# An RWKV-7 mixer cut into three token groups and run between the expert-gather steps of a two-layer decoder, with ScalarE and VectorE taking each part in the step in which TensorE makes it

## The edit

The 36 units of both layers become one unbroken row of steps on each engine. The mixer of layer 1 is cut into three token groups (tokens 0 to 127, 128 to 255, the 32 samples), and each group into labelled parts. A table (`pace`) says which parts lie at which step of a window of eight units (128 steps): group 0 in units 8 to 15, group 1 in 16 to 23, the samples in 24 to 31. On each engine `Weave.at_step` issues the parts due right behind that engine's own share of the step; the offset between the engines (`lag`) is 0 on all three. Every group loads the mixer's matrices and the layer's query matrix again, twelve tiles of 2.1 MB and some smaller ones. The conditioning products of both layers now all stand ahead of the first gather, in turn with the convolution's products. The rings have five buffers per table, seven where the mixer's storage is not in use. The loops are written out.

```diff
 UNITS = 18
-RING = 8
-WRING = 4
+SLOTS = DEPTH * UNITS
 BANKS = 4
...
+BASE, EXTRA = 5, 2
+FRING, WRING = 4, 3
+ADA_TILES = [(layer, j) for layer in range(DEPTH) for j in range(12)]
...
+NM_ACT = {5: 3, 6: 2, 9: 1, 10: 0, 13: 2, 16: 2, 19: 2}
+NM_ACT_S = {5: 2}
+WINDOW_AT, WINDOW_SLOTS = (8, 16, 24), 8
+FINAL_AT, FINAL_SLOTS = (32, 34), 2
...
+    else:
+        norms = [[], []]
+        for q in range(2):
+            norms[q] = [(f"gn{q}{i}", 0, 0.8) for i in range(6)] + [(f"ty{q}", 1, 1.1), (f"gt{q}", 0, 1.2)]
+        for q in range(2):
+            late = norms[0] if q else []
+            for i in range(NM_STEPS):
+                s.append((f"nm{q}_{i}", 2, 5.5 if i == 1 else 1.4))
+                if i >= 3:
+                    s += late[:1]
+                    late = late[1:]
...
+def pace(stages, steps):
+
+    total, done, limits = sum(s[2] for s in stages), 0.0, []
+    ends = []
+    for s in stages:
+        done += s[2]
+        ends.append(done)
+    for t in range(steps):
+        limits.append(sum(e <= total * (t + 1) / (steps - 3) + 1e-9 for e in ends))
+    return limits
+
...
+PACE = {("m", g): pace(MIXER[g], 16 * WINDOW_SLOTS) for g in range(3)}
...
+class Weave:
+
+
+    def __init__(self, key, gen):
+        self.key, self.gen = key, gen
+        self.order, self.limits, self.begin = ORDER[key], PACE.get(key, ()), BEGIN.get(key, SLOTS)
+        self.at = 0
+        self.step()
+
+    def step(self):
+        label = next(self.gen, None)
+        at = len(self.order) if label is None else self.order[label]
+        assert at >= self.at, (self.key, label)
+        self.at = at
+
+    def upto(self, limit):
+        while self.at < min(limit, len(self.order)):
+            self.step()
+
+    def at_step(self, u, k, lag):
+        t = (u - self.begin) * TOPK + k
+        if 0 <= t < len(self.limits):
+            if t == len(self.limits) - 1:
+                self.upto(len(self.order))
+            elif t >= lag:
+                self.upto(self.limits[t - lag])
+
+    def finish(self):
+        self.upto(len(self.order))
+
+
...
+    def place(slots, prevs, last, j, wide):
+        allowed = range(BASE + EXTRA if wide else BASE)
+        best = min(allowed, key=lambda s: (last.get(s, -1), s))
+        slots[j], prevs[j] = best, last.get(best)
+        last[best] = j
+
+    for s in range(-1, SLOTS):
+        wide = 1 <= s < WINDOW_AT[0] or s > WINDOW_AT[2]
+        for k in range(TOPK):
+            if s >= 0:
+                place(v_slot, v_prev, v_last, s * TOPK + k, wide)
+            if s + 1 < SLOTS:
+                place(u_slot, u_prev, u_last, (s + 1) * TOPK + k, wide)
+    return u_slot, u_prev, v_slot, v_prev
+
+
+U_SLOT, U_PREV, V_SLOT, V_PREV = slot_tables()
...
+        for g in range(3):
+            n = 0
+            for name in ("wr", "wk", "wv"):
+                for j in range(2):
+                    tile(f"{name}{j}.{g}", n % WRING, GROUP[f"{name[1]}p{4 * j}.{g}"])
+                    n += 1
+            tile(f"l1.{g}", 0, GROUP[f"lm2.{g}"], 3)
+            tile(f"l2.{g}", 1, GROUP[f"l25.{g}"], 3)
+            for j in range(2):
+                tile(f"wo{j}.{g}", j, GROUP[f"wo{4 * j}.{g}"])
+            for j in range(4):
+                tile(f"q{j}.{g}", (2 + j) % WRING, GROUP[f"q{4 * j}.{g}"])
+
...
+                def part(name, wname, rhs, m):
+                    w = load_wait(f"{wname}{m // 4}.{g}") if m % 4 == 0 else wtile(f"{wname}{m // 4}.{g}")
+                    stage, j = f"{name}{m - m % 4}.{g}", m % 4
+                    o = group(stage) if j == 0 else ps[:, GROUP[stage] % BANKS, :]
+                    for k in range(DC):
+                        ins = pe.matmul(o[:, j * n:(j + 1) * n], w[:, k, j * P:(j + 1) * P], rhs[:, k, :], start=(k == 0), stop=(k == DC - 1))
+                    if j == 3:
+                        done(ins)
+
+                yield "nrm"
...
+                        for step in range(NM_STEPS):
+                            yield f"nm{q}_{step}"
+                            products(q, step)
...
-            experts(0)
-            norm(2)
-            ada("ad4")
-            rwkv()
-            turn_keys(1)
-            experts(1)
-            norm(4)
...
+            weaves = [Weave(("m", g), mixer(g)) for g in range(3)] + [Weave(("f", t), last(t)) for t in range(3)]
+            for u in range(SLOTS):
+                layer, lu = u // UNITS, u % UNITS
+                tile = 3 * layer + lu // 8
+                acc = 4 + 2 * (tile % 2)
+                first, final = lu in (0, 8, 16), lu in (7, 15, 17)
+                if first and tile >= 2:
+                    pe.wait_ge(s_tile, tile - 1)
+                for k in range(TOPK):
+                    pe.wait_ge(s_scaled, u * TOPK + k + 1)
+                    rows = RV[V_SLOT[u * TOPK + k]]
+                    for c in range(DC):
+                        m = pe.matmul(ps[:, acc + c // 4, c % 4 * P:(c % 4 + 1) * P], rows[:, c * P:(c + 1) * P], ident[:],
+                                      start=(first and k == 0 and c % 4 == 0), stop=(final and k == TOPK - 1), is_transpose=True,
+                                      skip_group_check=True)
+                    m.then_inc(s_vdone, 1)
+                    for w in weaves:
+                        w.at_step(u, k, 0)
+            weaves[5].finish()
...
+                def squarings(q, step):
+                    to = NM_ACT if g < 2 else NM_ACT_S
+                    for par in range(2):
+                        T = (NT if g < 2 else NTS[0:n])[:, par]
+                        copy(f"nm{q}_{step}.{g}", par, T[:, to[step]], lambda o: o[0:n, 0:4 * n].rearrange("p (h t) -> p h t", h=4))
...
+                        for step in range(NM_STEPS):
+                            if step in NM_ACT:
+                                yield f"nm{q}_{step}"
+                                squarings(q, step)
...
+            weaves = [Weave(("m", g), mixer(g)) for g in range(3)] + [Weave(("f", t), last(t)) for t in range(3)]
+            for u in range(SLOTS):
+                e = u % 2
+                if u + 2 < SLOTS:
+                    for g in range(3):
+                        if u + 2 == UNITS + 8 * g:
+                            for i in range(4 if g < 2 else 1):
+                                taken(f"sc{i}.{g}")
+
+                    act.wait_ge(s_sel, u * NSEL + NSEL)
+                    act.activation(SCUR[:, e].rearrange("p a k -> p (a k)"), SCALL[:, (u + 2) % UNITS, :], ACT.Copy).then_inc(s_scur, 1)
+                gelu(u, 1)
+                for k in range(TOPK):
+                    if k == 10 and u + 1 < SLOTS:
+                        gelu(u + 1, 0)
+                    if k == 13 and u + 2 < SLOTS:
+                        gate_exp(u + 2)
+                    if k % 8 == 0:
+                        act.wait_ge(s_coef, u * 2 + k // 8 + 1)
+                    j = u * TOPK + k
+                    act.wait_ge(v_land[V_SLOT[j]], V_LAND[j])
+                    act.activation(RV[V_SLOT[j]], RV[V_SLOT[j]], ACT.Copy, scale=CF[:, e, k:k + 1]).then_inc(s_scaled, 1)
+                    for w in weaves:
+                        w.at_step(u, k, 0)
+            weaves[5].finish()
...
+                            if step not in NM_ACT:
+                                yield f"nm{q}_{step}"
+                                products(q, step)
...
+            weaves = [Weave(("m", g), mixer(g)) for g in range(3)] + [Weave(("f", t), last(t)) for t in range(3)]
+            for u in range(SLOTS):
+                chosen = choose(u + 2) if u + 2 < SLOTS else iter(())
+                for k in range(TOPK):
+                    if k == 2 and u in (18, 26, 34):
+                        tile_out({18: 2, 26: 3, 34: 4}[u])
+                    if k == 3:
+                        coef(u, 1)
+                    if u + 1 < SLOTS:
+                        if k == 8:
+                            v_indices(u + 1)
+                        for g in range(3):
+                            if k == 0 and u + 1 == UNITS + 8 * g:
+                                for i in range(2):
+                                    gone(f"hr{i}.{g}")
+                        z_of(u + 1, k)
+                        if k == 14:
+                            coef(u + 1, 0)
+                    for _ in range(2 * (1 <= k < 7) + (k == 7)):
+                        next(chosen, None)
+                    for w in weaves:
+                        w.at_step(u, k, 0)
...
+                    get_v(u, k)
+                    if u + 1 < SLOTS and (u > 0 or k >= BASE):
+                        get_u(u + 1, k)
```

More of the change, by code:

```diff
@@ L95 @@
     _n += _count
+for _kind, _all in (("m", MIXER), ("f", FINAL)):
+    for _g in range(3):
+        for _name, _count, _ in _all[_g]:
+            if _count:
+                GROUP[f"{_name}.{_g}"] = _n
+                _n += _count
+def pace(stages, steps):
[7 more added lines that the diff above has]
+    return limits
@@ L235, in build @@
```

(277 more changed lines are left out.)

2267 lines of the change are left out of this document (1114 added, 1153 removed).

## The program it belongs to

```python
def wkv_scan(r, w, k, v, a, b, s0):
    def step(S, inp):
        rt, wt, kt, vt, at, bt = inp
        sa = jnp.einsum('bhij,bhj->bhi', S, at)
        S = S * wt[:, :, None, :] + sa[..., None] * bt[:, :, None, :] + vt[..., None] * kt[:, :, None, :]
        return S, jnp.einsum('bhij,bhj->bhi', S, rt)
...
def rwkv_mixer(...):
    xr, xw, xk, xv, xa, xg = [h + xx * mix[i] for i in range(6)]
    r, k, v = xr @ wr, xk @ wk, xv @ wv
    # decay, a and g by two small matrices each; normed kk; bonus
    y, S = wkv_scan(r_h, decay, k_h, v_h, -kk, kk * a_h, s0)
    # group norm over heads, bonus, gate
    return (y * g) @ wo, h[:, -1], S, v_first

def peer_ffn(h, wq, k1, k2, u_tab, v_tab):
    q = (h @ wq).reshape(-1, PEER_HEADS, D_QUERY)
    # top 16 of 128 keys in each half, then top 16 of the 256 sums: eidx, gate
    z = gelu(einsum('cd,chkd->chk', h, u_tab[eidx]))
    return einsum('chk,chkd->cd', gate * z, v_tab[eidx])

for i in range(DEPTH):
    x = x + gt_m * mixer(modulate(rmsnorm(x, g_mix[i]), sh_m, sc_m))
    x = x + gt_f * peer_ffn(modulate(rmsnorm(x, g_ffn[i]), sh_f, sc_f), ...)
return rmsnorm(x, g_final), states
```

## Baseline

| | |
|---|---|
| time, median of 3 runs | 2699.94 us (2698.42 to 2711.16) |
| profiled execution: its own time, its span | 2708.42 us, 2706.7 us |
| busy TensorE, VectorE, ScalarE, GpSimd | 1991.5, 1382.9, 1032.4, 1311.4 us |
| bytes moved by DMA, mean rate | 717.42 MB, 265 GB/s |
| start up to the gathers, 0 to 270 us | DMA busy share 0.65, 232 GB/s |
| gathers of layer 1, 1880 to 2690 us | DMA busy share 0.96, 363 GB/s |

### Profiler output for the unedited kernel

One profiled execution on the slowest core, in us unless ns is written; L12 is line 12 of the kernel. 1 busy time (PEld: TensorE's weight loads), 2 busy tenths in 40 slices (PEclk: granted clock), 3 DMA queues, 4 the chain that ended last, 5 costly groups with the idle time before them and its releaser, 6 DMA issues.

```text
span 2706.7 us, 32207 instructions
## 1 busy us (share of the span) xinstructions
PE 1991.5 (74%) x10179; PEld 1593.8 (59%) x10179; DVE 1382.9 (51%) x3386; ACT 1032.4 (38%) x1308; POOL 1311.4 (48%) x1216
## 2 busy tenths in 40 slices
PE   6998866666666666699489998879666666666667
PEld 3676745555545554576289887657555555555555
DVE  1032665656665655232862443735656565656552
ACT  2201344454544444513212111211555444544545
POOL 2000577777787777400000000004777777777774
PEclk8899965655655555799689888979655555565656
DMA  9843799999999999743200000444999999999996
GB/s 357 293 157 122 274 352 357 359 364 362 378 333 354 383 369 387 299 141 123 79 9 1 1 1 10 109 144 168 336 373 383 355 382 361 382 376 371 370 379 246
DMA packets 242655, 717.42 MB, mean 265 GB/s; under 512 B 39673, under 2 KB 45057, under 8 KB 242557
## 3 DMA queue, kind: packets, MB, share of 16 engines
q0 software_dynamic: 165888, 604.05, 59.6%
q1 hardware_dynamic: 62212, 105.00, 11.1%
q10 hardware_dynamic: 14456, 7.06, 1.0%
HBM read 712.38 MB, written 3.65 MB: 265 GB/s over the span
## 4 chain that ended last, share of the span: by engine, by line
PE 36%; issue 19%; DMA 18%; POOL 15%; DVE 6%; ACT 5%; POOLq 1%; ACTq 0%; DVEq 0%; SPq 0%
POOL ARENA L1871 15%; PE ps L557 14%; DMA ARENA<-in_peer_v,CURV 12%; PE ps L646 5%; PE ps L774 5%; DMA ARENA<-in_peer_u,CURU 4%; ACT ARENA L1114 2%; PE ps L534 1%; PE ps L756 1%; DMA W<-in_w_ada 1%; PE ps L520 1%; PE ps L510 1%; PE ps L619 1%; DVE ARENA L1609 1%; DVE W L1721 1%
## 5 line engine op out<-in xcount | busy, mean ns | idle before, releaser
L646 PE MATMUL ps<-ident,ARENA 128*128 128x128 f32 x4608 | 1030.4, 399 | 564.8 <-ACT ARENA L1114 561.8
L646 PEld LDWEIGHTS ps<-ident,ARENA 128*128 128x128 f32 x4608 | 832.6, 209 | 762.6 <-ACT ARENA L1114 750.1
L1871 POOL DMA_INDIRECT ARENA<-in_peer_u,CURU x576 | 623.4, 1082 | 1170.4 <-DVE ARENA L1424 978.6
L1449 DVE SCALAR_TENSOR_TENSOR ARENA<-ARENA 128x1024 f32<-128x1024 f32 x576 | 702.6, 1224 | 576.0 <-DMA ARENA<-in_peer_u,CURU 574.2
L1114 ACT ACTIVATE ARENA<-ARENA,CF 128x1024 f32<-128x1024 f32 x576 | 659.3, 1146 | 792.5 <-DMA ARENA<-in_peer_v,CURV 789.9
L1871 POOL DMA_INDIRECT ARENA<-in_peer_v,CURV x576 | 672.1, 1167 | 188.9 <-issue 166.8
L557 PE MATMUL ps<-H,W 128*128 128x288 f32 x1024 | 256.7, 415 | 3.0 <-DVEq L1800 2.8
L557 PEld LDWEIGHTS ps<-H,W 128*128 128x128 f32 x1024 | 198.9, 195 | 58.8 <-DVEq L1800 3.0
L967 ACT ACTIVATE W<-ps 128x512 f32<-128x512 f32 (+2 forms) x97 | 55.8, 577 | 231.4 <-PE ps L774 171.4
L967 ACT ACTIVATE ARENA<-ps 128x512 f32<-128x512 f32 (+4 forms) x106 | 55.0, 541 | 201.7 <-PE ps L557 85.2
L774 PE MATMUL ps<-W 128*128 128x128 f32 (+1 forms) x1088 | 127.6, 282 | 0.1
(11 more groups left out here) (282 smaller groups left out, 1617.3 us busy)
## 6 DMA issues: line engine op xcount, KB each, us to landing
W<-in_w_ada SPq DMA_DIRECT2D x24, 2048.0 KB, 12.9
W<-in_peer_wq SPq DMA_DIRECT2D x8, 2048.0 KB, 8.2
W<-in_conv_w_in SPq DMA_DIRECT2D x6, 2048.0 KB, 15.4
ARENA<-in_peer_u,CURU POOLq DMA_INDIRECT x576, 6.2
ARENA<-in_peer_v,CURV POOLq DMA_INDIRECT x576, 6.2
W<-in_conv_w_out SPq DMA_DIRECT2D x2, 2048.0 KB, 7.9
W<-in_rwkv_wr SPq DMA_DIRECT2D x2, 2048.0 KB, 26.7
W<-in_rwkv_wk SPq DMA_DIRECT2D x2, 2048.0 KB, 10.2
```

Source lines behind the costliest of these rows:

```text
L646: m = pe.matmul(ps[:, acc + c // 4, c % 4 * P:(c % 4 + 1) * P], RVV[:, k % RING, c * P:(c + 1) * P], ident[:], start=(first and k == 0 and ...
L1449: v.scalar_tensor_tensor(RU[:, k % RING, :], RU[:, k % RING, :], 1.0, h, ALU.mult, ALU.mult, accum_out=ZB[:, e, k:k + 1]).then_inc(s_z, 1)
L1871: pool.indirect_dma_start(ring[:, k % RING, :], None, tab, bass.IndirectOffsetOnAxis(ap=idx[:, k:k + 1], axis=0)).then_inc(landed[k % RING ...
```

## Timing with the edit

Slower: a run takes 1.8% more time than it did.

The changed kernel takes 2755.24 us (median of 10 runs, 2737.55 to 2779.16) against 2704.64 us (10 runs, 2694.80 to 2712.33) for the kernel before: 1.0184 times as long, 95% interval 1.0151 to 1.0216. The slowest of its ten runs (2779.16 us) counts as slow and is left out of the ratio. It was predicted to be some 290 us faster.

The account below looks back on a forecast made before the run. Transfers (at least 3.4 us) and ScalarE's circle (about 4.5 us) were to bound window steps, 4.0 us on average. Start 305, plain steps 553, windows 1536 and tail 15 us sum to 2410 us, range 2190 to 2620 us.

Parts of the forecast that it names:

- this circle: Window steps at offset 0: ScalarE scales, TensorE turns and makes the part, ScalarE empties two banks, then scales again; about 4.5 us.
- the mixer would go under the transfers: Mixer stretch, some 660 us with DMA busy only 0.21: the change removes it and puts its work under the transfers.
- The start: Before the steps: 270 us plus an estimated 35 us for conditioning products that move there, 305 us.
- the plain steps: Outside the windows: 192 steps at 2.88 us, 553 us; a tail of about 15 us comes on top.
- the other side: Windows: dependent head products put two or three parts in one step, VectorE is waited for; 4.9 us, about 2755 us.
- the price of a step in which ScalarE has a part: Windows: about 4.5 us for such a step, estimated as half of the steps; 4.0 us average over all window steps.
- the transfers' 3.4 us: Windows: 0.21 MB of loads beside a step's 1.05 MB at 364 GB/s make a step take at least 3.4 us.
- the rule of the estimate: Window steps: half hold a ScalarE part of eight matmuls, 1.0 us; a few hold two that depend on each other.

## Looking back

### Why the prediction was wrong

The change wove a recurrent mixer, cut into three token groups, between the steps in which expert rows are gathered; TensorE, ScalarE and VectorE each take their share of a mixer part in the same step. It was forecast to drop from 2700 to 2410 us and came out at 2755 us, 1.8% slower than before. In the kernel before ScalarE scales no gathered rows for 768 us while the mixer runs; the change closes that gap, but the 384 steps that now carry the mixer (the windows) cost 823 us more than as many plain steps of 2.79 us would.

**The main cause of the loss is that ScalarE takes its share in the step in which TensorE makes it.** With ScalarE alone moved one step behind TensorE the kernel took 2416.64 us, with ScalarE and VectorE moved 2401.88 us, with VectorE alone moved 2756.04 us. So one step of distance on one engine is worth some 340 us, and it turns a loss of 1.8% into a gain of 11%. The other parts of the change (token groups, weights loaded three times, rings of five buffers, conditioning products at the front) are in all of these kernels and cost less than the weaving saves.

**How it works.** ScalarE takes its instructions in the order of the program, and it also scales the gathered rows that TensorE turns in every step. With no distance it scales, waits for TensorE to turn those rows and make the part, empties the banks, and only then scales the next rows, which TensorE waits for. In the windows where mixer and gathers run together TensorE stood 177 times and 417 us in front of rows not yet scaled; with both engines one step behind it was 74 times and 148 us. Where ScalarE's part needs VectorE's part of the same step the single wait is longer: one decay exponential kept ScalarE 7.12 us and TensorE 8.66 us. But there are few such waits, and the distance did not remove them: at that line ScalarE waited 24.0 us in the windows without distance and 25.8 us with both engines one step behind.

**What the prediction had right.** It named this circle and let it run through ScalarE. It held that the mixer would go under the transfers: it did, no long stretch is left with idle DMA engines. The start and the plain steps came out as summed, within 45 us each (336 us for 305, 526 for 568); the start by two errors that nearly cancel, since the kernel before scales its first rows at 332 us and not at 270, and the moved conditioning products added 4 us and not 35. It even named the time of the other side, 4.9 us a step and about 2755 us, but as the unlikely case, and that the number fits is in part luck: it was to come from several parts in one step and from waiting for VectorE. The 138 steps with one ScalarE part took 6.2 us already, against 6.7 us for the 39 with more, and moving VectorE alone gained nothing.

**The step that failed is the price of a step in which ScalarE has a part, and in it TensorE's share.** The prediction put such a step at 4.5 us, in half of the window's steps, with the transfers' 3.4 us for the others (1.26 MB at 364 GB/s are 3.46 us, so this was rounded a little low): 4.0 us on average. By the parts' table and the times between turnings in the trace, ScalarE has a part in 177 of the 384 steps, near the half assumed; those took 6.3 us on average (1116 us), the other 207 took 3.8 us (778 us), of which TensorE was busy 3.4. Together that is 4.93 us a step. In the 6.3 us TensorE was busy 4.0 us and idle 2.3 us. The 4.5 us had 2.1 us for TensorE (turning 1.09, part 1.0) and 2.4 us for ScalarE's scaling and emptying: the wait has the size that the prediction gave it, TensorE's share is nearly twice as long. With both engines one step behind, the 177 steps take 4.3 us (3.4 busy, 0.9 idle) and the other 207 stay near 3.8 us (3.85): the whole gain lies in the steps in which ScalarE has a part.

Three things made TensorE's share too small:

- The part was priced at eight matmuls of 0.12 us, 1.0 us. The trace shows two records for each f32 product that isn't a turning: sixteen records, 1.95 us. The count of 1024 records in the row used for the price said so already, since the program makes 512 such products. The Trainium skill, "FP8 and Floating Point Precision", TensorE Precision Notes, says that true FP32 takes four passes through the array. The trace has only the two records and shows no passes, so no run here bears the four out.
- One part of eight records in each step was the rule of the estimate. The steps with a ScalarE part held 16.7 records on average besides the turning, and over all 384 steps TensorE was busy 3.66 us a step. In the state updates three of four parts are ScalarE's and each needs the one before: steps with such parts took 9.4 us, 5.2 us with the engines one step behind (27 steps of the two prompt windows).
- The waits lowered TensorE's clock. In the first window it was granted 0.77 of full speed on average, a mix of its two levels (1.2 and 2.4 GHz), and 0.87 with both engines one step behind; over the three windows the same instructions were busy 1404 us and 1242 us. So the idle time that the waits made (178 us of the difference) was paid nearly a second time in slower products (162 us). The Trainium skill, "TensorE: Matmul & The Clock Gate", Part 1, says that a gate passes half of the clock's pulses unless the engine has been busy. The rows of the prompt windows agree in direction. Those of the samples' window do not: from 1980 to 2100 us TensorE was busy 110 of 120 us, with products of 32 columns, at a granted clock of 0.50.

**The rivals that fell.** One is that TensorE's added work made the windows long. It did grow. The mixer's and queries' projections, done for 128, 128 and 32 tokens instead of 288, are busy 362 us; before, the records of the same kind at 288 columns came to about 0.25 us each, and the new 2304, three times as many, cost 0.16 us each, so on average a third of the columns costs nearly two thirds of the time. But with half of these products left out the kernel still took 2649.63 us in one run, 106 us less, and one step of distance gained more than three times as much with all of them in place. The other is that rings of five buffers made the gathers late: in the windows ScalarE waited only 62 us for rows that had not landed, and the rings are the same in the kernels with a step of distance.

### What to carry to other kernels

When work of one pipeline is woven into the steps of another, an engine that feeds the next step must not wait in this step for what the fed engine makes; give it one step of distance, and look first at the engine that stands in both circles (here ScalarE), since moving the other one gained nothing. Price a step by the whole loop, wait by wait, from the records of the trace (count the records against the products of the program), and add the clock: here 178 us of idle time on TensorE came with 162 us of slower products.

### What the runs showed of the hardware

The price of a product with few columns was not expected. All three runs of records below stand at a granted clock of 0.50; the first is of a prompt group with 128 columns, the others of the samples' group with 32 (timeline of the changed kernel):

```profile
756.32 3.62 PE L858 MATMUL ps<-ARENA 128*128 128x128 f32 x16
...
1996.22 6.95 PEld L858 LDWEIGHTS ps<-ARENA 128*128 128x128 f32 x32
1996.44 6.87 PE L858 MATMUL ps<-ARENA 128*128 128x32 f32 x32
...
2004.86 3.46 PE L858 MATMUL ps<-ARENA 128*128 128x32 f32 x16
```

That is 0.215 us for a record with 32 columns and 0.226 us for one with 128, and the weight loads fill the whole time: a quarter of the columns saves almost nothing. The samples' 32 tokens cost even more TensorE time in the projections than a prompt group of 128, 164 us against 100 us for as many records (first and third window):

```profile
L858 PE MATMUL ps<-ARENA 128*128 128x128 f32 x768 | 99.6, 290 | 3.8 <-DVEq L1833 2.1 <-DVEq L2114 1.7
...
L858 PE MATMUL ps<-ARENA 128*128 128x32 f32 x768 | 164.1, 394 | 15.3 <-issue 11.2 <-DVEq L1833 4.1
```

The difference is the clock: sixteen records of 128 columns take 1.95 us where the full clock is granted. In the samples' projections only 0.50 was granted, the lower of its two levels (1.2 GHz), though TensorE was busy nearly all of the time:

```profile
1980.00:2100.00 120.00, 110.39 (x535) 108.21 (x534) 36.57 (x116) 23.89 (x32) 37.30 (x36) 0.50 0.68 226
```

So the samples' window (632 us, granted clock 0.64) is as long as the prompt's (636 and 626 us). With both engines one step behind its clock was 0.68; what keeps it low there was not tested.
